# Gate-matrix one-hots: comparison and scaling in one VectorE instruction per token

**Profiler page.** One profiled execution on the slowest core, in us unless ns is written; L12 is line 12 of the kernel. 1 busy time (PEld: TensorE's weight loads), 2 busy tenths in 40 slices (PEclk: granted clock), 3 DMA queues, 4 the chain that ended last, 5 costly groups with the idle time before them and its releaser, 6 DMA issues. The chain is left out here.

```text
span 4451.4 us, 46833 instructions
## 1 busy us (share of the span) xinstructions
PE 3835.7 (86%) x16385; PEld 2566.4 (58%) x16385; DVE 3085.2 (69%) x5492; ACT 1123.1 (25%) x3328; POOL 1616.2 (36%) x1125
## 2 busy tenths in 40 slices
PE   6985679888789989999999996889868889888987
PEld 4875657568564444454444443676756556555654
DVE  5868778468789997797777762153888966666663
ACT  2324323112941111111111112231191111111111
POOL 4225457100015555465555542200002444444431
PEclk7997889999999999999999997989999999999998
DMA  3110046547359999999999991203548999999995
GB/s 129 58 47 1 1 155 200 183 139 231 161 201 406 414 415 408 420 412 419 417 418 416 412 380 53 91 1 106 166 189 334 414 418 416 419 414 417 419 416 201
DMA packets 350600, 1214.99 MB, mean 273 GB/s; under 512 B 24928, under 2 KB 164384, under 8 KB 263328
## 3 DMA queue, kind: packets, MB, share of 16 engines
q0 software_dynamic: 92160, 671.13, 36.1%
q1 hardware_dynamic: 254464, 527.25, 32.6%
q10 hardware_dynamic: 3744, 13.63, 0.8%
HBM read 1160.43 MB, written 51.48 MB: 272 GB/s over the span
## 5 line engine op out<-in xcount | busy, mean ns | idle before, releaser
L2198 PE MATMUL peer_bank<-h,peer_work 128*128 128x512 f32 x2560 | 1199.3, 617 | 183.4 <-POOL peer_work L1660 183.2
L1649 POOL DMA_INDIRECT ring<-in_uv,peer_idx x508 | 728.7, 1434 | 1391.1 <-DVE peer_idx L1968 974.9
L2198 PEld LDWEIGHTS peer_bank<-h,peer_work 128*128 128x128 f32 x2560 | 504.3, 198 | 761.0 <-issue 536.4
L2038 DVE CUSTOM_DVE_ANT_0 ring<-ring,peer_fb 128x1024 f32<-128x1024 f32 x508 | 655.7, 1291 | 41.6 <-DMA ring<-in_uv,peer_idx 40.2
L2189 PE MATMUL peer_bank<-peer_fTD,h 128*128 128x384 f32 (+1 forms) x2048 | 576.7, 435 | 14.5 <-DMA h<-in_uT 13.1
L2189 PE MATMUL peer_bank<-peer_fTD,peer_work 128*128 128x384 f32 (+1 forms) x2048 | 572.2, 433 | 0.0
L2010 DVE SCALAR_TENSOR_TENSOR peer_acc<-ring,peer_wts,peer_acc 128x1024 f32<-128x1024 f32 x313 | 424.0, 1355 | 209.2 <-ACT peer_wts L1722 209.0
L1660 POOL TENSOR_TENSOR peer_work<-ring,peer_work 128x384 f32<-128x384 f32 (+1 forms) x256 | 253.3, 990 | 766.1 <-ACT ring L1763 419.6
L2189 PEld LDWEIGHTS peer_bank<-peer_fTD,h 128*128 128x128 f32 x2048 | 391.5, 191 | 218.8 <-issue 60.4
L2189 PEld LDWEIGHTS peer_bank<-peer_fTD,peer_work 128*128 128x128 f32 x2048 | 389.2, 190 | 203.6 <-issue 61.8
L1763 ACT ACTIVATE ring<-peer_bank 128x384 f32<-128x384 f32 (+1 forms) x256 | 111.6, 436 | 1427.5 <-PE peer_bank L2189 1427.5
(11 more groups left out here) (288 smaller groups left out, 5112.2 us busy)
## 6 DMA issues: line engine op xcount, KB each, us to landing
h<-in_vb SPq DMA_DIRECT2D x256, 512.0 KB, 9.2
peer_work<-in_wqm SPq DMA_DIRECT2D x144, 512.0 KB, 4.4
h<-in_uT SPq DMA_DIRECT2D x128, 512.0 KB, 9.7
peer_work<-in_uT SPq DMA_DIRECT2D x128, 512.0 KB, 8.3
att_ada<-in_ada_w SPq DMA_DIRECT2D x40, 1024.0 KB, 5.1
gd<-ring SPq DMA_DIRECT2D x40, 1024.0 KB, 3.8
peer_work<-gd SPq DMA_DIRECT2D x16, 1536.0 KB, 32.8
peer_work<-gd SPq DMA_DIRECT2D x16, 1024.0 KB, 26.9
```

What stands on the lines that cost most here:

```text
L1649: nc.gpsimd.indirect_dma_start(ring[plan.slot[p]], None, core.dram[f"uv{layer}"], bass.IndirectOffsetOnAxis(ap=idx[:, g % 2, k:k + 1], axi ...
L2038: nc.vector.tensor_tensor_reduce(u, u, fb[g % 2][:], 1.0, 0.0, ALU.mult, ALU.add, dots[:, g % 2, k:k + 1]).then_inc(S["dot"], 1)
L2198: last = nc.tensor.matmul(bank[:, 2 * d + half, :], W[:, j % 3, d * P:(d + 1) * P], v_slot[j % 4][:, half * 512:half * 512 + 512], start=( ...
```

**Timings so far.**

- time, median of 3 runs: 4451.46 us (4449.87 to 4454.45)
- profiled execution: own time, span: 4453.44 us, 4451.4 us
- granted clock of the profiled execution: 0.939
- busy PE, DVE, ACT, POOL: 86%, 69%, 25%, 36%
- stage of the gate matrices, layer 0: 1097.8 to 1258.8 us
- ACT busy in it: 158.75 us
- PE, DVE busy in it: 113.66 us, 123.40 us
- stage of the gate matrices, layer 1: ends at about 3339 us

**Task.**

```python
e = take_along_axis(i1, ci // 16) * 128 + take_along_axis(i2, ci % 16)   # 128 picks for a token
gate = softmax(sc, axis=-1)
act = gelu(einsum('thkd,td->thk', u[e], x))
y = einsum('thk,thkd->td', gate * act, v[e])
```

**Modification.** DVE no longer compares four tokens' first keys in one instruction. It runs one TENSOR_SCALAR for each token, which compares iota with the token's first key and multiplies by the token's gate, both scalars read from memory per partition. ACT's four scaled copies per block are gone, with their semaphore. The right one-hots are made as before.

```diff
-            def weighted_hot(n):
-                d, q = divmod(n, 32)
-                act.wait_ge(S["eqA"], n + 1)
-                for t in range(4):
-                    at = 4 * q + t
-                    last = nc.scalar.activation(hotA[:, n % HOTS, t, :], hotA[:, n % HOTS, t, :], ACT.Copy,
-                                                scale=pT[:, d % 2, 2, at:at + 1])
-                last.then_inc(S["hotA"], 1)
...
-            weighted_hot(0)
             for d in range(nd):
                 for q in range(32):
                     if d == 1 and q == 31 and nd == 3:
                         move_picks(2)
-                    if 32 * d + q + 1 < 32 * nd:
-                        weighted_hot(32 * d + q + 1)
                     move_G(d, q)
...
-                nc.vector.tensor_tensor(hotA[:, n % HOTS], iota128.unsqueeze(1).to_broadcast([P, 4, P]),
-                                        pT[:, d % 2, 0, 4 * q:4 * q + 4].unsqueeze(2).to_broadcast([P, 4, P]),
-                                        ALU.is_equal).then_inc(S["eqA"], 1)
+                for t in range(4):
+                    at = 4 * q + t
+                    last = nc.vector.tensor_scalar(hotA[:, n % HOTS, t, :], iota128, pT[:, d % 2, 0, at:at + 1],
+                                                   pT[:, d % 2, 2, at:at + 1], ALU.is_equal, ALU.mult)
+                last.then_inc(S["hotA"], 1)
                 nc.vector.tensor_tensor(hotB[:, n % HOTS], iota128.unsqueeze(1).to_broadcast([P, 4, P]),
                                         pT[:, d % 2, 1, 4 * q:4 * q + 4].unsqueeze(2).to_broadcast([P, 4, P]),
                                         ALU.is_equal).then_inc(S["hotB"], 1)
```

More of the change, by code:

```diff
@@ L1507, in peer @@
         names = ("iota", "skT", "rows", "gated", "added", "mixed", "ssq", "std", "fn", "tr", "fT", "hspill", "fspill",
-                 "fback", "q", "qT", "s", "sc", "found", "rt", "gsub", "gexp", "idx", "pk", "tpk", "pT", "hotA", "hotB", "eqA",
+                 "fback", "q", "qT", "s", "sc", "found", "rt", "gsub", "gexp", "idx", "pk", "tpk", "pT", "hotA", "hotB",
                  "G", "Ge", "dot", "act", "w", "acc", "gend", "hb", "S", "gelu", "W", "V", "gates", "home", "tail",
```

**After the run.** The edit hardly moved the run time (-0.34%).

The changed kernel takes 4432.2 us (median of 6 runs, 4429.9 to 4435.4) against 4449.0 us before: ratio 0.9966, 95% interval 0.9957 to 0.9976. In a second comparison the ratio was 0.9968 (0.9955 to 0.9980). The profiled execution has a span of 4428.6 us, at the same granted clock, 0.939.

A forecast was written before the change was run, and what follows sets the result against it. The prediction took ACT to bound the stage at 1.64 us a block and DVE to become the limit at 1.57. That gave 11 us, plus half of the start gain: 4438 us, range 4395 to 4460.

The forecast's parts named there:

- a shorter pace: Steady blocks of four tokens: 1.57 us a block expected where one took 1.64, worth 11 us.
- ACT bounds the stage, DVE becomes the limit: One-hot blocks: ACT's copies (1.38 us) and eviction (0.69) set 1.64 us a block; without 1.3 us of it, DVE limits.
- Cost of a small instruction: DVE's four new TENSOR_SCALARs per block: about 0.24 us apiece expected with partial overlap, so 1.57 us a block.
- The careful reading: DVE's small instructions at 0.35 us, 0.27 apiece with 0.08 overlap: 1.69 us a block, +7 us over 160 blocks.
- Two elements a cycle: DVE's small instructions: 768 elements take 0.40 us plus 0.28 fixed, so 128 elements would take 0.35 us.
- a slower case: DVE's small instructions don't reach two elements a cycle: 0.33 us each, 1.93 a block, 4490 us.
- Start of the stage: Each layer's stage start: PE can use DVE's three ready blocks at once, about 3 us twice; half was entered.
- Other stages untouched: Stages ahead of and behind this one: not touched, and the end of PE's part moves with it.

**Why the forecast of 4438 us came close though its terms were missed.**

The forecast was 4438 us, range 4395 to 4460, 14 us below the 4451.5 us known then; the kernel takes 4432 us, against 4449 us for the kernel before in the same comparison. The main cause of the gain is that the chain of one-hots no longer passes through ACT. The two stages that build the gate matrices became 10.8 us shorter (273.1 to 262.3 us). About half of this is a head start: with a kernel in which DVE was kept from preparing blocks before the stage, the stages took 5.3 us more. The forecast added 11 us for a shorter pace and 3 us for the start. The traces show 3.4 us for the pace, and the larger rest at places where the pace doesn't rule. That the sum came out near is luck: its terms were missed in opposite directions.

- **ACT bounds the stage, DVE becomes the limit.** Right. DVE's idle time in 100 us fell from 28.0 to 0.7 us while ACT's rose from 0.5 to 63.5, and with one more small instruction in each block, added to the changed kernel, every block became 0.26 us longer and the kernel 47 us slower.
- **Cost of a small instruction.** The careful reading was 0.35 us long and 0.27 from start to start. Measured: 0.332 and 0.256; they overlap by 0.08 us, as the wide comparisons do. But the sum took 0.24, on the hope that the instructions overlap more, in part as those with constants do. That is the step that failed: a block takes 1.63 us, not 1.57, against 1.65 before, and 0.021 us times 160 is 3.4 us instead of 11.
- **Two elements a cycle.** The forecast set 0.35 us of length at two elements a cycle against a slower case in which the doubled rate fails, 0.33 us from start to start. Right: 0.33 long and 0.26 apart was measured. From 768 to 128 elements these instructions get shorter by 0.54 ns for each element less (680 to 332 ns), and instructions on two tensors, from 512 to 128 elements, by 1.04 ns (691 to 291 ns). The Trainium skill, VectorE: DVE Perf Modes, section "Mode 2×_2P", says that an fp32 `tensor_scalar` with source and destination in SBUF can reach twice the rate, which a `tensor_tensor` can't. By that rule the trace agrees: 0.54 against 1.04 ns. The Trainium skill, VectorE: DVE Perf Modes, section "The TRN2 errata", says that SBUF-source operations pay a fixed cost per instruction, so that many small tiles pay it many times. The trace agrees: the same 512 elements cost 0.61 us from start to start in one comparison and 1.03 in four small instructions, in spite of the doubled rate.
- **Start of the stage.** Right in kind. It was put at 3 us a layer, and then entered by half without a reason. Without the head start the stage of layer 0 took 4.0 us longer and that of layer 1 1.3 us: 5.3 us, near the full 6 and not the 3 that were entered.
- **What was overlooked.** At the third tile of layer 0 DVE had waited 3.29 us for keys that ACT moves behind its scaled copies; now it waits 0.65, and ten blocks around it take 17.0 instead of 18.4 us, 1.1 us beyond the pace. Also overlooked was ACT's wait for the first store of results to land, 4.45 us. It costs the changed kernel nothing, since four PSUM banks take it up. In a kernel that had the head start but kept ACT's copies behind it, PE stood still for 2.5 us there, against 0.5 in other blocks, and the stage of layer 0 gained 1.2 us in all.
- **Other stages untouched.** Not contradicted: between the two traces of before and the two of the changed kernel the span without the two stages is 4178.8, 4171.3, 4166.3 and 4175.5 us, in no order that goes with the change.

The parts: head start 5.3, pace 3.4, tile change 1.1. The remaining 1.0 us lies in the first blocks too: from the start of the last scores to the start of the fifth block it is 10.4 us in each layer without the head start, and 10.4 to 12.0 us in the kernel before. Still open: the medians of two comparisons differ by 17 and 14 us (in the second, the means by 12.2), the stages account for 10.8. That is a ratio of 0.9976; the interval of the second comparison (0.9955 to 0.9980) contains it, that of the first (0.9957 to 0.9976) just reaches it. Whether a few us more are real could not be told, as the span outside the stages scatters by 12 us between traces.

**What to carry to other kernels.**

When work moves from a limiting engine to one with idle time, compare the new sum with the old pace, counting small instructions from start to start: here ACT came to idle for 1.03 us a block, and 0.02 us a block was gained, since DVE became the limit at once. Then look at the places where the pace does not rule, the start of the stage, changes of tile, and late stores. An engine taken out of a producer chain gives the chain a head start and slack there, and this was most of the gain. And judge a difference of some tenths of a per cent by the length of the stage in the trace, since the rest of the span can move by more than the whole gain.

**What the runs showed of the hardware that was not expected.**

- The length of a row is less steady than its place. In one trace of the changed kernel the four small instructions are 1.10 us long and the wide one 0.67, in another of the same kernel 1.17 and 0.74, and the blocks follow each other every 1.63 us in both. ACT's eviction was 0.57 to 0.80 us long in the kernel before, with copies around it, and 0.59 to 0.61 when alone. What an instruction costs is read from start to start.
- TENSOR_SCALARs with two constants follow each other closer than those with two scalars from memory: seven of 128 elements took 1.10 us together, 0.16 each at most, against 0.26 from start to start.
- In the changed kernel the first store of results, issued at 1099.15 us just behind six loads of 512 KB, took 10.8 us to land. In the kernel before it was issued at 1106.46 us, behind the same loads, and took 6.9. The median of the same store is 3.8 us in both. That the loads are the reason was not tested.
